# Ten mixer weight items as three products of split halves, and one modulation group moved to the routing

**Profiler page.** The page is one execution under the profiler, slowest core; times in us unless marked ns, Lnnn a source line. Parts: engine busy times, 40 slices in busy tenths (PEclk is TensorE's granted clock), DMA queues, the critical chain, the costliest instruction groups (busy, mean ns, idle before and its releaser), DMA issues.

```text
span 1506.2 us, 19427 instructions
## 1 busy us (share of the span) xinstructions
PE 1357.3 (90%) x7975; PEld 936.7 (62%) x7975; DVE 598.4 (40%) x993; ACT 394.0 (26%) x589; POOL 166.4 (11%) x212
## 2 busy tenths in 40 slices
PE   4989998869999888988997798799999997999997
PEld 2764454447554444444443585589999866799997
DVE  1137633243111111111111652756555575665555
ACT  1102032113000000000001444644333445443333
POOL 2000101011312311221130100000000030000000
PEclk8999999969999999999999899999999999999999
DMA  8998983314999999999999648354544757236530
GB/s 341 402 384 322 406 329 116 140 70 180 419 423 425 427 425 429 423 428 426 429 424 404 207 183 314 127 189 160 200 171 167 238 188 237 84 133 204 194 111 28
DMA packets 110679, 410.66 MB, mean 273 GB/s; under 512 B 5768, under 2 KB 50953, under 8 KB 85022
## 3 DMA queue, kind: packets, MB, share of 16 engines
q1 hardware_dynamic: 108046, 403.87, 68.8%
q0 software_dynamic: 2288, 4.93, 1.2%
q10 hardware_dynamic: 288, 1.05, 0.2%
HBM read 408.72 MB, written 1.12 MB: 272 GB/s over the span
## 4 chain that ended last, share of the span: by engine, by line
PE 65%; DMA 23%; DVE 7%; ACT 3%; issue 1%; SPq 0%; POOL 0%; DVEq 0%; ACTq 0%
DMA ring<-in_w_e_up 21%; PE bank L1428 15%; PE bank L1024 9%; PE bank L977 9%; PE bank L1469 8%; PE bank L1218 6%; PE bank L1015 4%; PE bank L929 3%; DMA ring<-in_w_in 2%; PE bank L1252 2%; PE bank L1230 1%; PE bank L886 1%; PE bank L1204 1%; PE bank L955 1%; ACT hT L1581 1%
## 5 line engine op out<-in xcount | busy, mean ns | idle before, releaser
L1218 PE MATMUL bank<-ring,hT 128*64 128x256 f32 x2048 | 231.5, 382 | 26.4 <-DMA ring<-in_w_e_up 14.9
L1218 PEld LDWEIGHTS bank<-ring,hT 128*64 128x64 f32 x2048 | 145.1, 137 | 103.0 <-DMA ring<-in_w_e_up 24.2
L1428 PE MATMUL bank<-h_high,w_high_part 128*128 128x256 f32 x640 | 181.2, 283 | 1.5 <-DVE ring_low L2503 1.5
L2503 DVE TENSOR_TENSOR ring_low<-ring,w_high_part 128x2048 fp32r<-128x2048 f32 x66 | 150.9, 2292 | 76.3 <-ACT w_high_part L1836 75.2
L1428 PE MATMUL bank<-h_high,ring_low 128*128 128x256 f32 x640 | 181.1, 283 | 0.0
L1428 PE MATMUL bank<-h_low,w_high_part 128*128 128x256 f32 x640 | 181.1, 283 | 0.0
L1252 PE MATMUL bank<-ring,phase 128*64 128x512 f32 x512 | 119.5, 603 | 22.9 <-DMA ring<-in_w_e_down 16.6
L1836 ACT CAST w_high_part<-ring 128x2048 fp32r<-128x2048 f32 x64 | 121.3, 1902 | 59.1 <-PE bank L1469 59.1
L1428 PEld LDWEIGHTS bank<-h_high,w_high_part 128*128 128x128 f32 x640 | 122.8, 192 | 2.6 <-DVE ring_low L2503 1.9
L1428 PEld LDWEIGHTS bank<-h_low,w_high_part 128*128 128x128 f32 x640 | 122.8, 192 | 0.7
L1428 PEld LDWEIGHTS bank<-h_high,ring_low 128*128 128x128 f32 x640 | 122.8, 192 | 0.0
(11 more groups left out here) (401 smaller groups left out, 1843.9 us busy)
## 6 DMA issues: line engine op xcount, KB each, us to landing
ring<-in_w_e_gate SPq DMA_DIRECT2D x32, 2048.0 KB, 24.2
ring<-in_w_e_up SPq DMA_DIRECT2D x32, 2048.0 KB, 23.3
ring<-in_w_e_down SPq DMA_DIRECT2D x32, 2048.0 KB, 23.2
ring<-in_ada_w SPq DMA_DIRECT2D x24, 2048.0 KB, 10.6
ring<-in_f_w_in SPq DMA_DIRECT2D x44, 1024.0 KB, 7.6
ring<-in_w_ada SPq DMA_DIRECT2D x12, 2048.0 KB, 15.7
ring<-in_f_w_out SPq DMA_DIRECT2D x22, 1024.0 KB, 5.6
ring<-in_w_in SPq DMA_DIRECT2D x10, 2048.0 KB, 15.3
```

What stands on the lines that cost most here:

```text
L1218: last = pe.matmul(sc[0][64 * n:64 * n + 64, m * 256:(m + 1) * 256], xw[:, b % 2, k, :], s[:, k, n * 256:(n + 1) * 256], start=(k == 0), s ...
L1428: last = pe.matmul(sc[m][:, u * S:(u + 1) * S], w[z][:, k, u, :], (hhi, hlo)[y][:, k, :], start=(k == 0 and z == y), stop=(k == KC - 1 and ...
L2503: dve.tensor_tensor(unit(kind, g, ring_low), unit(kind, g), hi.bitcast(F32), ALU.subtract).then_inc(w_low, 1)
```

**Starting point.**

| | us |
|---|---|
| median of three runs | 1503.34 (1502.01 to 1504.44) |
| the profiled execution, its own time | 1508.12 |
| its span | 1506.2 |
| TensorE busy | 1357.3 (90%) |
| VectorE busy | 598.4 (40%) |
| ScalarE busy | 394.0 (26%) |
| GpSimd busy | 166.4 (11%) |

**Reference program.**

```
mod = silu(c) @ w_ada + b_ada                  # six modulation rows of 1024; two more such products for the second part
h = modulate(rmsnorm(x), sh1, sc1)
z = h @ w_in                                   # glu_a glu_b q k v o | i f | g_a g_b
u = silu(layernorm(causal conv31(glu_a * sigmoid(glu_b))))
y_a = u @ w_conv_out
hm = mlstm(silu(conv4(q, k)), v, i, f), normed per head, times sigmoid(o)
y_b = hm @ w_m_out
y = (sigmoid(g_a) * y_a + sigmoid(g_b) * y_b) @ w_out
x = x + gt1 * y
x = x + gt2 * mixture of experts(modulate(rmsnorm(x), sh2, sc2))   # 32 experts, two for each token
```

**Change tried.** Ten items (`w_in4` to `w_in9`, `conv_out`, `m_out`, `w_out0`, `w_out1`) are multiplied as three `fp32r` products. Each takes two plan positions: its own, and a `high` position behind it that no load fills. ScalarE (`cast_in`) writes the high part into the place of the `high` position in two halves of 128 x 2048; VectorE (`low_first`) subtracts the first half's low part in place, GpSimd (`low_second`) the second half's. The activations are split too: `h_high` by ScalarE and `h_low` in place by VectorE once `w_in3` is done, the other three pairs by ScalarE or VectorE. Each of the first eight `w_in` items is followed by two modulation items; the sixth group (items 20 to 23) is loaded behind `w_out` and multiplied at `partial(20)` (behind the reads of `w_out`'s banks), `partial(21)` (behind `route`), `partial(22)` (behind `rank`) and `partial(23)` (behind the first gather, ahead of `gate_up(0)`); its `add_rows(5)`, store and `turn_rows(5)` follow there. `sga` moves out of `h`, which now holds the high parts.

```diff
-    after = [2, 3, 2, 3, 2, 3, 2, 3, 0, 0]
+    after = [2, 2, 2, 2, 2, 2, 2, 2, 0, 0]
...
+        if j >= 4:
+            plan[f"high_in{j}"] = g
+            g += 1
...
+    for name, k in (("conv_out", 1), ("high_conv", 1), ("m_out", 1), ("high_m", 1), ("w_out0", 1), ("high_w0", 1),
+                    ("w_out1", 1), ("high_w1", 1), ("ada5", 4), ("moe", 3 * NBLK), ("a_qkv", 6), ("ada6", 4), ("ada7", 4),
...
+        def parts_of(name, n, kc=KC):
+
+            g = plan[name]
+            size = SLOT // 2
+            return tuple(v[:, z % NS, n * size:(n + 1) * size].rearrange("p (c n) -> p c n", c=kc // 2)
+                         for v, z in ((ring_low, g + 1), (ring_low, g), (ring, g)))
...
+            def low_second(name, kc=KC):
+                s_ = SPLIT.index(name)
+                pool.wait_ge(in_high, 2 * s_ + 2)
+                high_, low_, w = parts_of(name, 1, kc)
+                pool.tensor_tensor(low_, w, high_.bitcast(F32), ALU.subtract).then_inc(in_low2, 1)
...
+            for name in ("w_in9", "conv_out", "m_out"):
+                low_second(name, KC if name == "w_in9" else CC)
             pool.wait_ge(hm_var, 1)
             root(mst[:, 24:32], mst[:, 8:16], mst[:, 16:24], P, LN_EPS, hm_rstd)
...
+            low_second("w_out0")
             pool.wait_ge(merged, 1)
+            load_mod(0, 2)
             load_mod(0, 5)
+            low_second("w_out1")
             wait_x(pool, 1)
+            load_gain(2)
+            load_bias(5)
...
+            def split_products(name, outs, ts, hi, lo, kc=KC, c0=0, ready=None, last_use=True):
+                s_ = SPLIT.index(name)
+                banks = [output(*o) for o in outs]
+                nk = kc // 2
+                for hf in range(2):
+                    pe.wait_ge((in_low, in_low2)[hf], s_ + 1)
+                    w = parts_of(name, hf, kc)
+                    for y, zs in ((0, (0, 1)), (1, (0,))):
+                        for bank_, t in zip(banks, ts):
+                            for k in range(nk):
...
+                                for z in zs:
+                                    last = pe.matmul(bank_[:, :], (hi, lo)[y][:, nk * hf + k, t * P:(t + 1) * P],
+                                                     w[z][:, k, c0:c0 + 512], start=(hf == k == y == z == 0),
+                                                     stop=(hf == 1 and k == nk - 1 and y == 1))
...
+            partial(20, bank_of("slot", 1))
...
+            partial(21, bank_of("slot", 1))
...
+            partial(22, bank_of("slot", 1))
...
+            partial(23, bank_of("slot", 1))
...
+            def cast_in(name, n=None, kc=KC):
+                s_, g = SPLIT.index(name), plan[name]
+                act.wait_ge(ring_used, g + 1 - NS + 1)
+                wait_item(act, g)
+                for n in (range(2) if n is None else (n,)):
+                    high_, _, w = parts_of(name, n, kc)
+                    act.copy(high_, w).then_inc(in_high, 1)
...
+            def low_first(name, kc=KC):
+                dve.wait_ge(in_high, 2 * SPLIT.index(name) + 1)
+                high_, low_, w = parts_of(name, 0, kc)
+                dve.tensor_tensor(low_, w, high_.bitcast(F32), ALU.subtract).then_inc(in_low, 1)
...
             glu()
+            add_rows(1)
+            u_taps(0, 7)
             q_conv(0)
-            add_rows(1)
-            u_taps(0, 3)
+            u_taps(7, 12)
+            filled(dve, "k", 1)
+            dve.wait_ge(lhs_high, 1)
+            dve.tensor_tensor(hlo[:, :, :], hT[:, :, :], hhi[:, :, :].bitcast(F32), ALU.subtract).then_inc(lhs_low, 1)
+            low_first("w_in4")
             q_conv(1)
-            u_taps(3, 9)
+            low_first("w_in5")
             add_rows(2)
-            u_taps(9, 14)
+            u_taps(12, 17)
+            low_first("w_in6")
+            u_taps(17, 22)
+            low_first("w_in7")
             add_rows(3)
-            u_taps(14, CONV_W)
+            u_taps(22, 27)
+            low_first("w_in8")
+            u_taps(27, CONV_W)
             add_rows(4)
-            add_rows(5)
```

More of the change, by code:

```diff
@@ L387, in half_of @@
             return ring[:, g % NS, 2048 * (n % 2):2048 * (n % 2) + 2048].rearrange("p (c n) -> p c n", n=512)
+        HIGH_SLOTS = [g for name, g in plan.items() if name.startswith("high")]
+        SPLIT = [f"w_in{j}" for j in range(4, 10)] + ["conv_out", "m_out", "w_out0", "w_out1"]
+        def parts_of(name, n, kc=KC):
[3 more added lines that the diff above has]
+                         for v, z in ((ring_low, g + 1), (ring_low, g), (ring, g)))
         LATE = plan["a_qkv"]
@@ L395, in wait_item @@
             v = 16 * (n // NS + 1)
+            if g < LATE:
+                v -= 16 * len([z for z in HIGH_SLOTS if z <= g and z % NS == g % NS])
             if i is not None:
@@ L553, in _ @@
             for j in range(2):
-                g = plan["w_out"] + j
+                g = plan[f"w_out{j}"]
                 load(slot(g, KC, 512), kxn(a["w_out"][0])[:, :, j * 512:(j + 1) * 512], g)
+            for n in range(20, 24):
+                ada(n)
             gate = a["w_e_gate"][0].rearrange("e (p c) n -> e p (c n)", c=KC)
@@ L744, in _ @@
                 root(rstd[:, 0, t:t + 1], stat[:, 0, t:t + 1], stat2[:, 0, t:t + 1], D, RMS_EPS, rstd_done)
-            for g in range(6):
-                store_rows(g)
-                if g + 2 < 6:
+            def low_second(name, kc=KC):
[3 more added lines that the diff above has]
+                pool.tensor_tensor(low_, w, high_.bitcast(F32), ALU.subtract).then_inc(in_low2, 1)
+            for g in range(5):
+                if g == 2:
+                    low_second("w_in5")
+                store_rows(g)
+                if g == 1:
+                    low_second("w_in4")
+                if g == 2:
+                    low_second("w_in6")
+                if g + 2 < 5:
                     load_bias(g + 2)
-                if g == 1:
-                    load_mod(0, 2)
-                    load_gain(2)
+                if g == 3:
+                    low_second("w_in7")
+                    low_second("w_in8")
                 if g == 2:
@@ L1123, in _ @@
             scores(1)
-            g = plan["w_in8"]
-            wait_item(pe, g)
-            w_in(8, 0, g)
+            w_in(8, 0, None)
             channel_sum("lnvar", usq_ready, 1, cacc)
@@ L1659, in _ @@
             gate_exp(1)
+            cast_in("w_in9")
             gb(0)
@@ L1682, in _ @@
                 empty(gained)
-            to_feature_major(hT)
+            cast_in("w_out0", 1)
+            for u in range(2):
+                for t in range(TT):
+                    empty(lambda b: act.copy(hT[:, 4 * u:4 * u + 4, t * P:(t + 1) * P], chunks(b)))
+            cast_in("w_out1")
             half_squares(1, BY_HALF)
@@ L2113, in _ @@
             weigh(1)
+            low_first("w_in9")
             finish(0)
@@ L2121, in _ @@
             weigh(2)
+            low_first("conv_out", CC)
             finish(1)
@@ L2138, in _ @@
             dve.tensor_reduce(mst[:, 8:16], cv, AX.X, ALU.add).then_inc(hm_var, 1)
+            low_first("m_out", CC)
             dve.wait_ge(hm_c, 1)
@@ L2153, in _ @@
             for t in range(TT):
+                s0 = slice(t * P, (t + 1) * P)
+                dve.wait_ge(tp_free, turned_rows[4] + 1 + t)
+                dve.wait_ge(hm_var, 1)
+                dve.tensor_copy(mhi[:, :, s0], hmT[:, :, s0]).then_inc(lhs_high, 1)
+                dve.wait_ge(lhs_high, 3 + t)
+                dve.tensor_tensor(mlo[:, :, s0], hmT[:, :, s0], mhi[:, :, s0].bitcast(F32), ALU.subtract).then_inc(lhs_low, 1)
+            low_first("w_out0")
+            for t in range(TT):
                 for n in range(2):
```

146 lines of the change are left out of this document (96 added, 50 removed).

**Estimate beforehand.** TensorE and DMA were both taken as full in the mixer, loads as filling the experts' loop; 2.8 + 5.2 + 5.5 - 0.5 - 1.2 - 0.3 = 11.5 us off 1503.34 gave 1491.8, range 1475 to 1502 (main case 1484 to 1499, chance 0.50).

**Outcome.** Change in run time: -0.67%.

The changed kernel took 1493.45 us (median of 4 runs, 1491.66 to 1495.06), the kernel before 1503.72 (4 runs beside it). The ratio is 0.9933, with a 95% interval of 0.9915 to 0.9951: 10.3 us faster. The profiled execution took 1495.03 with a span of 1493.2, where before it was 1508.12 and 1506.2. A second profile of the same program came to a ratio of 0.9941 [0.9924, 0.9958]. The forecast of 1491.8 is 1.7 us off, but the table shows that its parts did not all come where I put them.

The account below looks back on a forecast made before the run.

Parts of the forecast that it names:

- the two signs: Prediction wrong if `lnsum` starts before 190 or after 204 us, or if the experts' loop changes its length.
- the loop of loads: `w_in4` to `w_in8`: split items hold two of six ring slots, so loads set 17.4 us a step against 14.7 of work.
- Rival 2: `w_in4` to `w_in8`: loads are not the limit, TensorE works through at 14.7 us a step; 27.5 won, 1476 us; chance 0.08.
- GpSimd's subtraction: Second half of each split item: takes 4.5 us on GpSimd and costs VectorE's taps between 0 and 4.5 us.
- Rival 1: Mixer: GpSimd and VectorE don't stop each other; `lnsum` starts 7.4 us earlier, 20.4 won in all, 1483 us; chance 0.24.
- rival 3: `w_in5` to `w_in8`: GpSimd served only behind the taps, 4.5 us lost a step; `lnsum` at 215, time 1510 us; chance 0.10.
- Rival 4: Gain partly eaten: three loads take 21 us, not 19.5, clock costs its upper end; `lnsum` 203 to 209, 1498 to 1503; chance 0.08.
- taps, clock, chain and partial: Bounds of unknown costs: last tap 194.3 to 198.8, clock 0 to 4, chain to `merged` 3 to 11, partial 0 to 1.5 us.
- lnsum: the step that failed: Taps behind `w_in8`'s low part end at 197 us, so `lnsum` starts there instead of at 199.77: 2.8 us won.
- a clock term: At `lnsum`: TensorE is slower after standing still, 2 us lost, bounds 0 and 4.
- From lnsum to merged: Stretch from `lnsum` to the merged rows: 73.9 us instead of 79.1, 5.2 won.
- The tail and the routing: Behind `w_out`: 0.5 us lost on its last outputs, 1.2 on two load issues ahead of the root, 0.3 at `partial(23)`.

Follow-up runs that it names:

- The small GpSimd part: Changed kernel with GpSimd subtracting only 16 of each 512 columns, TensorE taking the first half's low part in its place: 1482.98 us, ratio 0.9855.
- the early `w_in7` part: Changed kernel with GpSimd's subtraction for `w_in7` ahead of `store_rows(3)` instead of behind it: 1493.93 us, ratio 0.9919.
- The late-four runs: Changed kernel with only `conv_out`, `m_out`, `w_out0`, `w_out1` split: 1480.62 us; the same with both halves' subtractions on VectorE: 1479.82 us.
- moving the two issues: Run with only `w_out` split, GpSimd issuing `load_gain(2)` and `load_bias(5)` behind the second norm's roots instead of ahead: 1476.45 us, ratio 0.9814.

**Why the prediction was right or wrong.**

**The time is right within 1.7 us, the way to it is not.** I forecast a lead of 11.5 us at the start of the loop and none behind it. It was 6.6 there, and 3.8 came in the loop. That the loop changed its length is one of the two signs that I had named for being wrong. With the last expert's end as long as in the profiles of before, the time would have been some 4 us more, near 1498: still in the forecast's own range, but 6 us above the forecast. That it came within 1.7 us is in part luck: the stretch that made up for the lost lead had no term in my sum.

**The product, the start of w_in4, the loop of loads: as worked out.** An item takes 11.1 us where TensorE has not stood still (`w_in5`, from 131.07 to the modulation item behind it at 142.18), as forecast. The starts of w_in4 to w_in7 are 116.4, 131.1, 151.7 and 168.9, where I had 118.3, 133.0, 153.1 and 167.8. The low part of `w_in8` ends at 189.4 (187.9). The casts wait for `in_w_in` each time; the load of `w_in5` takes 11.2 us from its issue, those of `w_in6` to `w_in8` 17.0 to 17.9. Rival 2, the loop of loads not the limit, falls with that.

**GpSimd's subtraction: size and effect as taken, order not seen.** It takes 4.8 to 4.9 us in six of ten places and 4.5 in quiet (4.5 forecast; the 4.50 is in the run with only `w_out` split), and it stops the taps for nearly all of it: 3.7, 4.3 and 4.3 us of 4.9. Rival 1 falls. The small GpSimd part shows its world: 1483.0 us, the 1483 that I had worked out for it, though with `lnsum` at 195.9 where I had 192.4 and the loop's start 16 us ahead of before where I had 20.4, so that this match is in part luck too. What I had put down as a case of its own, GpSimd served only behind the taps (rival 3), does happen, but to one item of four, and it doesn't cost what I feared: the early `w_in7` part takes it away and the time stays. The taps behind `w_in8` were later in any case. Rival 4 wanted `lnsum` between 203 and 209; the two profiles (200.2 and 202.7) don't reach it. Its own terms don't reach it either: 1.5 us more a load, twice, on top of 197 is 200. Nor do the bounds add up as stated: the ends that I named for taps, clock, chain and partial give 1482.5 to 1500.5, not 1484 to 1499. The Trainium skill (SBUF — State Buffer, Who interferes with whom) says that a VectorE instruction with two SBUF inputs and a GpSimd instruction that reads SBUF exclude each other, and that the first to start wins. The 4.87 and 11.73 us agree, and so does the order of arrival at `w_in7`; the 7.20 us of the 128x64 subtraction add that a whole run of taps can count as the one that came first.

**lnsum: the step that failed.** I had it at 197, with 194.3 to 198.8 as bounds; it was 200.2, and 202.7 in the second profile. The first 3.2 us are two terms. The taps behind the low part of `w_in8` took 10.7, not 9.1: I took a part of GpSimd's 4.5 where my own reading of the earlier trace rows said a full stop. And that low part ended 1.5 later. `w_in6` began 1.4 us ahead of my figure, but TensorE had stood still ahead of it and then needed 3.75 + 1.91 us for twelve products that need 1.98 + 1.07 otherwise. So it was done at 165.3 and not at 164.2, and the release of its slots, and with it the next loads, came later. I had a clock term for the wait at `lnsum` alone, and that one came out (2 forecast; from `lnsum` to `w_in8`'s first product it is 7.4 us instead of 5.1). In the changed kernel each of the three stops of over 5 us had a slow start behind it.

**From lnsum to merged: 75.0 us** where I had 73.9, and 79.1 before. `conv_out` waited 3.0 for ScalarE (4.3 taken), the head norm's rows 4.0, and `m_out` took 13.4 rather than 11.1, again behind a wait. The late-four runs show that the gain of `conv_out` would be waited away without GpSimd as well; I had counted it in full and set the chain against it as separate costs, which came to much the same sum.

**w_out: 24.1 us, not 22.2.** The first sixteen products take 5.94 us instead of 3.79, at a granted clock of 0.50 from 279 to 283. That is the missed clock term once more. Of the splits it is still the one that pays. At full clock it takes 22.05 us instead of 27.73, as forecast; the 8.4 us between merged rows and norm against the run without splits hold 2.3 us of clock besides.

**The tail and the routing.** From the end of `w_out` to the norm's rows it is 5.3 us instead of 3.5 before: 1.8 lost, 1.7 forecast, and moving the two issues gives 1.4 of it back. At the routing I had a loss of 0.3; there was a gain of 1.6 us (54.2 instead of 55.8 from norm to loop). The partial rows lie in the waits, and the rank's products, behind `partial(21)` now, take 0.38 us a pair rather than 0.60.

**What I did not ask at all** was which part of the change pays. I worked out one lead from both, 12.4 us at `w_in7` (167.8 against 180.2), and then let it go to the taps. The moved group alone has `lnsum` 13.4 us earlier (186.4), since without splits the taps are done in time; the six splits of w_in4 to w_in9 take all of it away again.

**What to carry to other kernels.**

In this kernel shorter products on TensorE were worth nothing in the stretch in which the loads are full already, and as a split needs two ring slots it made those loads later: price each item of such a change by itself, and keep the ones where DMA has room, here `w_out` (7.7 us between the medians with and without its split, of which the profiles put 5.7 down to the products). A second engine's share of a subtraction is not free beside an engine that works from the same memory; ask what each side is doing when the other's instruction arrives, and put it ahead of a long run. A wait that stands out in the profile need not be the one that costs: take it away in thought first, and read what the next instruction waits for.

**What the runs showed of the hardware that I had not expected.**

- A GpSimd subtraction issued 1 us behind the first of a run of taps on VectorE is served behind the last: 11.37 us with 20 taps, 17.71 with 36, and 7.20 for one of 128x64 elements that takes 0.61 alone. Issued ahead of the run it takes 4.90, and the 20 taps take 11.7 instead of 8.0.
- The price falls on the smallest instruction too: 128x2 elements on VectorE took 4.11 us beside GpSimd's subtraction, 0.16 otherwise.
- TensorE's clock was at half behind waits of 5 to 16 us in nearly all places (eight products of 512 columns in 3.4 to 3.8 us, not 1.98). Behind a wait of 1.97 us it was slow in two profiles (3.09 and 3.24 us) and not in two others (2.06). `w_out`'s first sixteen split products took 3.9 us in four profiles and 5.6 to 6.1 in seven, behind a wait of 0.7 us in all of them.
